# One 512-column operand for both activation parts in layer 1's MLP

## The diff under test

For layer 1's MLP the three matmuls of 256 columns per k-tile become two: the high weight meets the high and low activation parts as one operand of 512 columns (two stripes of 256, one from each part), and the low weight meets the high part with 256 columns. Products with the low part land in the second half of the PSUM bank. The halves are added when the bank is emptied: for hidden units ScalarE copies the second half to Y, VectorE adds the first half and then does relu and square in one instruction; for output units VectorE does a second gated add. The layer 1 copies of H (for the MLP) and HID lie where layer 0's lie, and the distance between the two parts grows from 4096 + 48 to 4096 + 64 elements of 4 bytes. Layer 0's MLP keeps its three matmuls.

```diff
-        H2 = sb("H2", [P, 2, SPLIT + PLACE], F32R, b1)
+        H2 = sb("H2", [P, 2, SPLIT + 64], F32R, b1)
...
-        HID2 = sb("HID2", [P, 2, SPLIT + PLACE], F32R, sm)
+        sb("place_hid", [P, 32], F32, sm)
+        HID2 = sb("HID2", [P, 2, SPLIT + 64], F32R, sm)
...
+        def both(t, k):
+            c0 = 2 * N * k
+            return t[:, :, c0:c0 + N]
...
-        HIDh, HIDl = ([placed(HID2, layer, part) for layer in range(2)] for part in range(2))
+        HIDh, HIDl = ([placed(HID2, 0, part) for layer in range(2)] for part in range(2))
...
-        Hdx = (lambda k: Hh[1][:, k, 0:N], lambda k: Hl[1][:, k, 0:N])
+        Hdx = (lambda k: Hh[0][:, k, 0:N], lambda k: Hl[0][:, k, 0:N])
...  ScalarE, in the loop over a quarter's units
+                        if layer == 1 and j < 8:
+                            act.wait_ge(sem("w_used"), 16 * it + (u0 + j + 1))
+                            act.wait_ge(sem("hid_a"), 8 * it + (h0 + j - 1))
+                            act.activation(Y[:, j % 2, 0:N], ps[:, HID_BANKS[j % 4], N:2 * N], ACT.Copy)\
+                               .then_inc(sem("hid_r"), 1)
                         split_hi(16 * it + v, v % SLOTS, 4 * it + (v // SLOTS + 1))
-                        if j < 8:
+                        if layer == 1 and j < 8:
+                            act.wait_ge(sem("hid_a"), 8 * it + (h0 + j + 1))
+                            act.activation(HIDh[layer][:, j, 0:T], M[:, j % 2, 0:T], ACT.Copy).then_inc(sem("hid_h"), 1)
+                        elif j < 8:
...  VectorE
+                    def summed(j):
+                        dve.wait_ge(sem("hid_r"), 8 * it + (h0 + j + 1))
+                        y = Y[:, j % 2, 0:N]
+                        dve.tensor_tensor(y, ps[:, HID_BANKS[j % 4], 0:N], y, ALU.add).then_inc(sem("hid_s"), 1)
+                        dve.wait_ge(sem("hid_s"), 8 * it + (j + 1))
+                        dve.scalar_tensor_tensor(M[:, j % 2, 0:N], y, 0.0, y, ALU.max, ALU.mult).then_inc(sem("hid_a"), 1)
+
+                    def gated_second(i):
+                        x = X[:, i, 0:N]
+                        dve.scalar_tensor_tensor(x, ps[:, 2 + i % 2, N:2 * N], adacol(s, 0, 40 + i), x, ALU.mult, ALU.add)\
+                           .then_inc(sem("mlp_part"), 1)
+                        dve.wait_ge(sem("mlp_part"), 8 * it + (i + 1))
+
                     for j in range(16):
                         v = u0 + j + AHEAD
+                        if s == 1 and j < 8:
+                            summed(j)
                         split_lo(16 * it + v, v % SLOTS)
...
+                            if s == 1:
+                                gated_second(i)
                             gated(s, 40, T)(i, ps[:, 2 + i % 2, :]).then_inc(sem("mlp_added"), 1)
...  TensorE
+            def mm2(bank, a, hi, wide, first, last):
+                pair = ps[:, bank, :].rearrange("p (s n) -> p s n", s=2)
+                if last:
+                    pe.matmul(ps[:, bank, 0:N], a[1], hi, start=False, stop=False)
+                    return pe.matmul(pair, a[0], wide, start=False, stop=True)
+                pe.matmul(pair, a[0], wide, start=first, stop=False)
+                return pe.matmul(ps[:, bank, 0:N], a[1], hi, start=False, stop=False)
...
-                                ins = mm3(ps[:, bank, 0:T], wtile((u0 + j) % SLOTS, P * k, P),
-                                          (b[0][:, k, 0:T], b[1][:, k, 0:T]), k == 0, k == KT - 1)
+                                w = wtile((u0 + j) % SLOTS, P * k, P)
+                                if layer == 1:
+                                    ins = mm2(bank, w, b[0][:, k, 0:N], both(H2 if j < 8 else HID2, k), k == 0, k == KT - 1)
+                                else:
+                                    ins = mm3(ps[:, bank, 0:T], w, (b[0][:, k, 0:T], b[1][:, k, 0:T]), k == 0, k == KT - 1)
```

More of the change, by code:

```diff
@@ L2078, in quarter @@
                             for j in group:
-                                b = ((Hh[layer], Hl[layer]) if j < 8 else (HIDh[layer], HIDl[layer]))
+                                b = ((Hh[0], Hl[0]) if j < 8 else (HIDh[layer], HIDl[layer]))
                                 bank = HID_BANKS[j % 4] if j < 8 else 2 + j % 2
-                                ins = mm3(ps[:, bank, 0:T], wtile((u0 + j) % SLOTS, P * k, P),
-                                          (b[0][:, k, 0:T], b[1][:, k, 0:T]), k == 0, k == KT - 1)
+                                w = wtile((u0 + j) % SLOTS, P * k, P)
[3 more added lines that the diff above has]
+                                    ins = mm3(ps[:, bank, 0:T], w, (b[0][:, k, 0:T], b[1][:, k, 0:T]), k == 0, k == KT - 1)
                                 if k == KT - 1:
```

## The computation

```python
def _mlp(h, w1, w2):                      # w1: 1024 x 4096, w2: 4096 x 1024
    a = jax.nn.relu(h @ w1)
    return (a * a) @ w2

hx = hx + gx2 * _mlp(_modulate(hx, norm2_g[i], sx2, cx2), mlp_w1[i], mlp_w2[i])
```

## Where the time went without the edit

| | |
|---|---|
| median of 3 runs | 1344.04 us (1343.63 to 1344.28) |
| profiled execution: time / span | 1345.25 us / 1343.3 us |
| mean granted TensorE clock | 0.993 |
| busy: PE / PEld / DVE / ACT | 97% / 86% / 74% / 50% of the span |
| chain that ended last: PE / DVE / issue / ACT | 83% / 7% / 3% / 3% |

### Its profile

One profiled execution on the slowest core, in us unless ns is written; L12 is line 12 of the kernel. 1 busy time (PEld: TensorE's weight loads), 2 busy tenths in 40 slices (PEclk: granted clock), 3 DMA queues, 4 the chain that ended last, 5 costly groups with the idle time before them and its releaser, 6 DMA issues.

```text
span 1343.3 us, 25050 instructions
## 1 busy us (share of the span) xinstructions
PE 1309.3 (97%) x9434; PEld 1159.7 (86%) x9434; DVE 989.3 (74%) x1734; ACT 668.2 (50%) x1358; POOL 194.9 (15%) x268
## 2 busy tenths in 40 slices
PE   7999999999999999999999999999999999999997
PEld 6786779988888888898996899999999988999967
DVE  6698778999887878978439565655665886855974
ACT  4327744631613315344238564566465566455573
POOL 0101213000000000123106500000220016020043
PEclk8999999999999999999999999999999999999998
DMA  8773134466985858834220344655475433455511
GB/s 309 277 235 126 49 111 142 154 222 211 323 305 210 292 208 294 300 112 156 95 95 1 110 148 167 207 183 172 141 267 175 145 130 106 160 162 175 171 50 47
DMA packets 67665, 233.15 MB, mean 174 GB/s; under 512 B 7280, under 2 KB 12400, under 8 KB 67312
## 3 DMA queue, kind: packets, MB, share of 16 engines
q1 hardware_dynamic: 67568, 231.84, 50.4%
HBM read 230.76 MB, written 1.05 MB: 173 GB/s over the span
## 4 chain that ended last, share of the span: by engine, by line
PE 83%; DVE 7%; issue 3%; ACT 3%; POOL 2%; DMA 2%; SPq 0%; ACTq 0%; DVEq 0%; POOLq 0%
PE ps L1721 24%; PE ps L1722 23%; PE ps L1723 23%; PE ps L1946 4%; PE ps L1975 3%; PE ps L2006 2%; DVE wlo L968 2%; DMA aring<-aall 2%; PE ps L1990 1%; POOL RS L1598 1%; DVE ps L1042 1%; DVE ps L1005 1%; ACT wk L730 1%; ACT whi L610 1%; DVE X L1388 1%
## 5 line engine op out<-in xcount | busy, mean ns | idle before, releaser
L968 DVE TENSOR_TENSOR wlo<-raw,whi 128x1024 fp32r<-128x1024 f32 (+1 forms) x284 | 346.5, 1221 | 147.3 <-ACT whi L610 141.6
L610 ACT ACTIVATE whi<-raw 128x1024 fp32r<-128x1024 f32 (+1 forms) x284 | 296.4, 1044 | 267.2 <-PE ps L1723 264.6
L1721 PE MATMUL ps<-H,whi 128*128 128x256 f32 (+1 forms) x896 | 300.8, 336 | 3.3 <-DVE wlo L968 1.0
L1722 PE MATMUL ps<-H,whi 128*128 128x256 f32 (+1 forms) x896 | 298.8, 334 | 0.0
L1723 PE MATMUL ps<-H,wlo 128*128 128x256 f32 (+1 forms) x896 | 297.0, 332 | 0.0
L1721 PEld LDWEIGHTS ps<-H,whi 128*128 128x128 f32 x896 | 168.8, 188 | 24.2 <-issue 5.5
L1723 PEld LDWEIGHTS ps<-H,wlo 128*128 128x128 f32 x896 | 168.7, 188 | 17.1
L1722 PEld LDWEIGHTS ps<-H,whi 128*128 128x128 f32 x896 | 168.9, 189 | 16.2
L1722 PE MATMUL ps<-HID,whi 128*128 128x256 f32 (+1 forms) x536 | 176.8, 330 | 0.0
L1721 PE MATMUL ps<-Gh,whi 128*128 128x256 f32 x624 | 175.9, 282 | 0.5 <-DVE Gl L1175 0.4
L1721 PE MATMUL ps<-HID,whi 128*128 128x256 f32 (+1 forms) x536 | 176.2, 329 | 0.0
(11 more groups left out here) (266 smaller groups left out, 2059.0 us busy)
## 6 DMA issues: line engine op xcount, KB each, us to landing
raw<-wall SPq DMA_DIRECT2D x270, 512.0 KB, 4.2
aring<-aall SPq DMA_DIRECT2D x144, 512.0 KB, 4.5
raw<-wall SPq DMA_DIRECT2D x14, 384.0 KB, 3.1
AL<-ali SPq DMA_DIRECT2D x14, 192.0 KB, 5.3
X<-xin SPq DMA_DIRECT2D x2, 1024.0 KB, 7.5
BI<-rpb SPq DMA_DIRECT2D x4, 512.0 KB, 9.5
out<-X SPq DMA_DIRECT2D x4, 256.0 KB, 2.4
cst<-const SPq DMA_DIRECT2D x1, 960.0 KB, 7.3
```

Of the source, the lines that this page charges most:

```text
L610: act.activation(whi[:, slot, 0:n], raw[:, slot, 0:n], ACT.Copy).then_inc(sem("w_hi"), 1)
L968: dve.tensor_tensor(wlo[:, slot, 0:n], raw[:, slot, 0:n], whi[:, slot, 0:n].bitcast(F32), ALU.subtract)\
L1721: pe.matmul(o, a[0], b[0], start=first, stop=False)
L1722: pe.matmul(o, a[0], b[1], start=False, stop=False)
```

## Measured

The edit cost 0.7% of the run time.

The changed kernel takes 1353.01 us (median of 6 runs, 1350.72 to 1357.13) where the kernel before took 1343.87 us beside it (6 runs, 1343.44 to 1344.28): slower by 9.1 us, ratio 1.007 with a 95% interval of 1.006 to 1.008. The profiled execution took 1353.76 us (span 1351.7 us). The runs spread more than before's: the changed kernel's spans went from 1348.6 us at a mean granted clock of 0.993 to 1355.0 us at 0.989.

A forecast was written before the change was run, and what follows sets the result against it. TensorE was taken to bound layer 1's MLP, with the added VectorE and ScalarE work reaching the path: 4 x 5.0 - 5.9 + 0.5 = +14.6 us, so 1358.5 us, 8 times in 10 between 1349 and 1366.

The forecast's parts named there:

- Unit 3's weight is split only behind unit 0's sums: Layer 1's MLP, each quarter: unit 3 waits for a copy, a rounding and a split, 0.38 + 1.04 + 1.23 us less 0.7.
- VectorE has no slack in the hidden half, and its eight turns set the waiting: 5.2 us a quarter: Layer 1's hidden units: eight 2.7 us turns end at 22.1 us, TensorE needs the eighth low part at 16.9.
- the forecast's picture: Layer 1's hidden half: VectorE's turns have no slack and TensorE waits for the eighth low part at unit 8.
- A fixed 11.5 ns for each matmul taken away, 5.9 us in all: Layer 1's MLP: columns stay, one matmul in three goes; 512 k-tiles at 11.5 ns each gain 5.9 us.
- The places of H and HID change nothing: Both layers' MLPs: new placing not expected to remove 11.5 ns from 2,560 matmuls (29 us, 1329 us); faster given 0.09.
- The last add costs 0.5 us: Layer 1's MLP: the longer last add was put at 0.5 us more in the sum.

## Review

### Why the forecast of a slower kernel held, and where its terms were off

The main cause: emptying a hidden unit's bank now puts an add and a max-multiply on VectorE in front of its weight split and the low part, and a copy on ScalarE in front of the next weight's rounding. In every quarter of layer 1's MLP TensorE then waits 2.20 us for the weight of unit 3, the first behind units 0 to 2, which run together, and 0.72 us for the eighth low part, at unit 8, the first that reads the hidden units. With 0.10 us by which the matmul behind each wait runs longer, that is 12.5 us in four quarters, where it was 1.7 before. With the hidden units emptied as before (relu, square and rounding on ScalarE, one subtraction on VectorE, the products with the low part left out) and all else changed, the kernel took 1341.6 us instead of 1353.0, and those waits were gone.

- **Unit 3's weight is split only behind unit 0's sums.** The forecast said so and put the wait at about 1.95 us (a copy, a rounding and a split less the 0.7 that units 1 and 2 run meanwhile); it is 2.20 us. From the start of the copy to unit 3 it took 2.64 us, as added up; but the copy began at 782.80, 0.52 us after unit 0's last matmul had started (782.28).
- **VectorE has no slack in the hidden half, and its eight turns set the waiting: 5.2 us a quarter.** This step failed, in two ways. A turn was put at 2.7 us (durations summed, 0.48 for the add, gaps of 0.04 between). The add took 0.42 us, and three of the four instructions start before the record of the one in front has ended (the low part's subtraction starts at 785.30 us, the split in front of it runs until 784.16 + 1.23 = 785.39): a turn is 2.26 us. The Trainium skill, "Perfetto Trace Analysis", in its section "DVE / Act Engine Instruction", says that a record ends with the acknowledgement of the write, while the next instruction may begin to fetch once the one before has finished executing. The trace agrees, by 0.08 to 0.09 us for these three. And the turns don't set the waits: at unit 6's sums VectorE has caught up with TensorE and itself waits 0.31 us. By the forecast's own sum, eight turns of 2.26 us would leave 1.6 us of waiting, less than the 2.92 measured, because TensorE stops twice for two chains of work: at unit 3 for the late split, and at unit 8 for a low part that stands behind another unit's split.
- **With the weight splits moved one unit ahead the forecast's picture does hold.** Then VectorE's turns stand back to back, the only wait is at unit 8, and it is 1.81 us. Only 1.1 us of a quarter's 48.2 was gained, and the kernel took 1348.3 us. So moving the splits alone doesn't repair it. Whether it would be enough to take the added work off VectorE, and leave ScalarE's copy where it is, was not tried.
- **A fixed 11.5 ns for each matmul taken away, 5.9 us in all.** Right in direction; the measured gain is a third smaller. The forecast's own counts, 176 matmuls of 512 columns and 336 of 256 in 40 us each, give 10.8 ns. Where the places are equal, between the kernel with the new places and three matmuls (46.48 us a quarter, 0.41 of them for a wait) and the one with two matmuls and the old eviction (45.54, 0.48 of them for a wait) lie 1.0 us: 8 ns a k-tile, 4.1 us in four quarters.
- **The places of H and HID change nothing.** Forecast on the ground that the fixed part is the same at both widths, and wrong. Put alone into the kernel before, they shortened layer 0's MLP by 2.6 us and lengthened layer 1's by 1.7 us.
- **The last add costs 0.5 us.** From the last matmul of layer 1's MLP to the first on VR in the stage behind it 4.09 us passed for 3.09, so 1.0 us; why it is more than the one add isn't shown.
- **The clock was not in the sum.** After one of the four waits at unit 3 the granted clock fell to 0.50, the lower of its two levels (1.2 of 2.4 GHz), and that quarter took 1.4 us longer. The Trainium skill, "TensorE: Matmul & The Clock Gate", in its section "HAM oscillation — how this bites in real kernels", describes a kernel whose matmuls wait again and again for data, so that the clock falls back and the next stretch starts slow. The trace agrees in part: after one wait of 2.45 us the clock fell, but only 1.5 us after the matmuls had started again, and after the three others of 2.38 to 2.46 us it stayed at 1.00. That the wait caused the fall is not shown.

The sum by what was measured, for layer 1's MLP: +10.8 (waits) - 4.1 (one matmul in three gone) + 1.7 (places) + 1.4 (clock) = +9.8 us of the +10.1 that the trace shows. With layer 0's -2.6 us and 1.0 us behind the MLP that makes about the 8.4 us between the two profiled spans. The added waits were forecast at 4 x 5.0 = 20 us, 9.2 too many; smaller gains and the terms that the forecast left out made up part of it, so that 1358.5 is only 5.5 us from 1353.0. To that extent the nearness is luck.

Open: why the places move the matmuls' spacing, and in opposite directions in the two layers. With the old eviction, matmuls on one unbroken run of 512 columns stood 0.235 us apart, about like those on two stripes (0.236), and two stripes at a distance of 4096 + 48 elements stood 0.230, so the stripes are not the cause. Which accesses meet was not tried.

### What to carry to other kernels

Here a matmul taken from the engine that bounds the stage was worth only its fixed part, 8 ns, since the columns stayed. Before such a gain is bought with work on a second engine, look for the points where the first engine will stop for that work, and add up the chain up to each of them, apart from whether the second engine keeps up over the whole stage. Where a queue serves both a stage's inputs and its outputs, look at what a new wait in it holds back: here an output's copy stood in front of the next input's rounding. A queue's turn is read from start to start, not from the sum of the durations.

### What the hardware showed that was not expected

Where operands lie, by shifts of 64 to 256 bytes, changed how fast matmuls follow each other, with the same instructions. In layer 0's MLP 512-column matmuls on H, whose high part starts at the same place in every run, stood 0.229 us apart with the parts 4096 + 48 elements of 4 bytes apart (in two kernels) and 0.227 with 4096 + 64. Those on HID stood 0.229 us apart in the kernel before, 0.232 with the same distance and HID starting 32 elements later, and 0.227 with 4096 + 64 and HID starting 64 later. So it isn't the distance alone: where HID starts counts too. The stage took 309.6, 311.9 and 307.0 us. In layer 1's MLP, with two matmuls a k-tile, 4096 + 64 gave 0.236 and 4096 + 48 gave 0.230 us between a 512-column matmul on H and the next: there the wider distance was the slower one.
